# Last pieces by blocks of tokens, norms block by block, and score products between the value pieces of the first attention

## The diff under test

In the first attention, TensorE makes one group of scores after each value piece from the fourth on. The mask is added by a product of two rounded 32-bit tiles instead of two full ones. Each group has softmax buffers of its own, and the banks are dealt out anew. The first three pieces of its output projection go by blocks.

The last three pieces of a stage (two in the feed-forward parts) are multiplied for tokens 0 to 127 first and then for 128 to 255; a new signal `half` tells of the first block. Norms wait for `half` in their first block. The rows of factors of the norms behind the expert layers are fetched during the expert layer, and the turning behind the second expert layer, whose result was not used, is gone. `piece` is as it was.

```diff
+    def last_rows(self, tag, n, banks, parts, ready=None):
+        for tb in range(TB):
+            for j, (xh, xl) in enumerate(parts):
+                if ready and tb == 0:
+                    self.e.wait_ge(*ready(j))
+                last = self.rows_block(n + j, tb, banks, xh, xl, False, j == len(parts) - 1)
+                if tb:
+                    last.then_inc(self.s.used.tick(n + j), 1)
+            if tb == 0:
+                last.then_inc(self.s.half.tick(tag), 1)
+    def product_out(self, tag, n, banks, xh, xl):
+        for k in range(KT - HELD):
+            self.rows(n + k, banks, xh[:, k, :], xl[:, k, :], k == 0, False)
+        self.last_rows(tag, n + KT - HELD, banks, [...])
...
+    def diff_scores(self, g):
+        e.wait_ge(*s.turned_copy(("df_kt", min(g, 1), 1)))
+        if g >= 2:
+            e.wait_ge(*s.heads_s(("df_exp", g - 2)))
+        for m in range(2):
+            for i, h in enumerate(heads):
+                e.matmul(out, d.qt[r, h, tb * P:(tb + 1) * P], d.kt[r, h, 0:n], start=True, stop=False)
+                last = e.matmul(out, t.ident_r[:, :], d.mask_r[:, tb * SEQ:tb * SEQ + n], start=False, stop=True)
...
+        for j in range(KT):          # TensorE, first attention
+            self.rows(begin["diff", "v"] + j, (0, 1, 2, 3), xh[:, j, :], xl[:, j, :], j == 0, j == KT - 1)
+            if j == 3:
+                self.diff_scores(0)
+            if j in (2, 3):
+                tb = j - 2
+                e.wait_ge(*s.heads_v(("df_rot_k", tb)))
+                for n in range(2):
+                    self.turn4(4 + 2 * tb + n, d.k[:, tb, n * HALF:(n + 1) * HALF], ("df_kt", tb, n))
+            if j >= 4:
+                self.diff_scores(j - 3)
+        self.diff_scores(len(DIFF_GROUPS) - 1)
...
+        for j in range(KT):          # VectorE, first attention
+            self.piece(begin["diff", "v"] + j)
+            next(work, None)
+            next(work, None)
+            if j >= 4:
+                self.diff_max(j - 4)
+            if j >= 5:
+                self.diff_weights(j - 5)
...
     def close_first(self, tag, y, close, first_bank, last_piece):
-        e.wait_ge(*s.used(last_piece))
         for tb in range(TB):
+            e.wait_ge(*(s.used(last_piece) if tb else s.half(tag)))
...
-        self.turned_lo(tag, self.t.xt_hi, self.t.xt_lo)
+        if tag != "11":
+            self.turned_lo(tag, self.t.xt_hi, self.t.xt_lo)
...
     def post_norm(self, tag, factor, parts=None):
-        self.inv_rms(tag, n.ss, factor, 2)
         e.wait_ge(*self.k.loaded(tag))
         for tb in range(TB):
+            self.inv_rms(tag, n.ss, factor, 2, (tb,))
...
-        e.wait_ge(*s.used(begin["peer0", "v"] + NKEY - 1))
+        e.wait_ge(*s.act_lo(("pr", 0, EARLY)))
         self.close_rows("01", t.peer[0].close)
...
-        e.wait_ge(*s.used(begin["peer1", "v"] + NKEY - 1))
+        e.wait_ge(*s.act_lo(("pr", 1, EARLY)))
         self.close_rows("11", t.peer[1].close)
```

More of the change, by code:

```diff
@@ L257, in place @@
         d.neg_lam, d.lprod = sb(c, "df_neg_lam", [P, 4]), sb(c, "df_lprod", [P, 2, HD])
-        d.s = [sb(c, f"df_s{i}", [P, 2, HALF]) for i in range(3)]
+        d.s = [sb(c, f"df_s{i}", [P, 2, HALF]) for i in range(len(DIFF_GROUPS))]
         d.at = [sb(c, f"df_at{i}", [P, HALF]) for i in range(2)]
@@ L261, in place @@
         d.ss = sb(c, "df_ss", [P, TB * DIFF_HEADS])
-        d.st = [sb(c, f"df_st{i}", [P, 3, 2, 4]) for i in range(3)]
+        d.st = [sb(c, f"df_st{i}", [P, 3, 2, 4]) for i in range(len(DIFF_GROUPS))]
         d.close = close_tiles(c, "00")
@@ L285, in place @@
                 p.hot_j = [sb(c2, f"hot_j{layer}{i}", [P, N_HOT, P]) for i in range(2)]
-            p.act_hi = [sb(c, f"act_hi{layer}{i}", [P, SEQ], R32) for i in range(2)]
-            p.act_lo = [sb(c, f"act_lo{layer}{i}", [P, SEQ], R32) for i in range(2)]
+            p.act_hi = [sb(c, f"act_hi{layer}{i}", [P, SEQ], R32) for i in range(ACTS)]
+            p.act_lo = [sb(c, f"act_lo{layer}{i}", [P, SEQ], R32) for i in range(ACTS)]
         with ExitStack() as c:
@@ L386 @@
     "used": "TensorE has used a piece of weights, and its products stand in their banks",
+    "half": "the first block of tokens has gone through all pieces of a stage",
     "turned": "TensorE has turned tiles of 128 x 128 into a bank",
@@ L528, in cols, with rows_block @@
         last.then_inc(s.used.tick(n), 1)
+    def rows_block(self, n, tb, banks, xh, xl, first, final):
+        e, bank = self.e, self.t.bank
+        hi, lo = self.t.hi[n % SPLIT], self.t.lo[n % SPLIT]
+        e.wait_ge(*self.s.weights_lo(n))
+        sh, sl = xh[:, tb * P:(tb + 1) * P], xl[:, tb * P:(tb + 1) * P]
+        left, right = bank[banks[2 * tb]][:, :], bank[banks[2 * tb + 1]][:, :]
+        e.matmul(left, sh, hi[:, 0:HALF], start=first, stop=False)
+        e.matmul(right, sh, hi[:, HALF:], start=first, stop=False)
+        e.matmul(left, sh, lo[:, 0:HALF], start=False, stop=False)
+        e.matmul(right, sh, lo[:, HALF:], start=False, stop=False)
+        e.matmul(left, sl, hi[:, 0:HALF], start=False, stop=final)
+        return e.matmul(right, sl, hi[:, HALF:], start=False, stop=final)
     def rows(self, n, banks, xh, xl, first, final):
-        e, s, bank = self.e, self.s, self.t.bank
-        hi, lo = self.t.hi[n % SPLIT], self.t.lo[n % SPLIT]
-        e.wait_ge(*s.weights_lo(n))
         for tb in range(TB):
[L536 to L544, removed]
+            last = self.rows_block(n, tb, banks, xh, xl, first, final)
+        last.then_inc(self.s.used.tick(n), 1)
     def product_rows(self, n, banks, xh, xl):
@@ L598, in diff @@
         for j in range(KT):
-            if j == 0:
-                e.wait_ge(*s.evac(("df_q", 1)))
-            self.rows(begin["diff", "k"] + j, (4, 5, 2, 3), xh[:, j, :], xl[:, j, :], j == 0, j == KT - 1)
+            self.rows(begin["diff", "k"] + j, (4, 5, 6, 7), xh[:, j, :], xl[:, j, :], j == 0, j == KT - 1)
             if j == 6:
[L603 to L608, removed]
@@ L609, in diff @@
-        for j in range(KT):
[L610 to L620, removed]
@@ L623, in diff @@
+        self.diff_scores(len(DIFF_GROUPS) - 1)
         e.wait_ge(*s.evac(("df_v", 1)))
-        for g, step in in_step(len(DIFF_GROUPS), 7):
+        for g, step in in_step(len(DIFF_GROUPS), 2):
             tb, n, heads = DIFF_GROUPS[g]
             if step == 0:
[L627 to L634, removed]
@@ L637, in diff @@
                     e.wait_ge(*s.heads_s(("df_at", g - 2)))
-                last = self.turn_weights(bank[4 + g % 2], d.s[g % 3][:, 0, :])
+                last = self.turn_weights(bank[g % 2], d.s[g][:, 0, :])
                 last.then_inc(s.heads_t.tick(("df_turned", g)), 1)
-            elif step == 5:
+            else:
                 e.wait_ge(*s.heads_s(("df_at", g)))
@@ L643, in diff @@
                     e.wait_ge(*s.heads_s(("df_o", g - 2)))
-                last = self.weigh(bank[6 + g % 2], d.at[g % 2], tb, heads,
+                last = self.weigh(bank[2 + g % 2], d.at[g % 2], tb, heads,
                                   lambda h, kb: d.v[:, kb, h * P:(h + 1) * P], False)
                 last.then_inc(s.heads_t.tick(("df_weighed", g)), 1)
-        self.turn_split("df_ot", d.o, lambda tb: s.heads_v(("df_normed", tb)))
-        e.wait_ge(*s.turned_lo(("df_ot", 1, 1)))
-        self.product_rows(begin["diff", "o"], (4, 5, 6, 7), d.ot_hi, d.ot_lo)
+        self.turn_split("df_ot", d.o, lambda tb: s.heads_v(("df_normed", tb)), 4)
+        n = begin["diff", "o"]
+        for tb in range(TB):
+            e.wait_ge(*s.turned_lo(("df_ot", tb, 1)))
+            for j in range(SPLIT):
+                last = self.rows_block(n + j, tb, (0, 1, 2, 3), d.ot_hi[:, j, :], d.ot_lo[:, j, :], j == 0, False)
+                if tb:
+                    last.then_inc(s.used.tick(n + j), 1)
+        for j in range(SPLIT, KT - HELD):
+            self.rows(n + j, (0, 1, 2, 3), d.ot_hi[:, j, :], d.ot_lo[:, j, :], False, False)
+        self.last_rows("00", n + KT - HELD, (0, 1, 2, 3), [(d.ot_hi[:, j, :], d.ot_lo[:, j, :]) for j in range(KT - HELD, KT)])
     def expert_scores(self, layer, h):
@@ L718, in peer @@
         for i in range(NKEY):
-            e.wait_ge(*s.act_lo(("pr", layer, i)))
-            self.rows(v + i, (0, 1, 2, 3), p.act_hi[i % 2], p.act_lo[i % 2], i == 0, i == NKEY - 1)
+            if i < NKEY - HELD:
+                e.wait_ge(*s.act_lo(("pr", layer, i)))
+                self.rows(v + i, (0, 1, 2, 3), p.act_hi[i % ACTS], p.act_lo[i % ACTS], i == 0, False)
+        self.last_rows(f"{layer}1", v + NKEY - HELD, (0, 1, 2, 3),
+                       [(p.act_hi[i % ACTS], p.act_lo[i % ACTS]) for i in range(NKEY - HELD, NKEY)],
+                       lambda j: s.act_lo(("pr", layer, NKEY - HELD + j)))
     def stick(self):
@@ L1096, in turned_hi, with turned_copy @@
                     s.turned_hi.tick((tag, tb, n)), 1)
-    def turned_copy(self, tag, dst, bank_of, scale):
```

(154 more changed lines are left out.)

128 lines of the change are left out of this document (43 added, 85 removed).

## The computation

```python
for layer in range(DEPTH):                 # first block
    if layer < N_A_LAYERS:
        mix = _diff_attention(x, w_qkv_a[layer], w_o_a[layer], ...)
    else:
        mix = _stick_breaking(x, w_q_b[j], w_o_b[j], k_sb, v_sb)
    x = _layer_norm(DEEPNORM_ALPHA * x + mix, ln_g[layer, 0], ln_b[layer, 0])
    ffn = _peer(x, peer_w_q[layer], peer_sub_keys[layer], peer_u[layer], peer_v[layer])
    x = _layer_norm(DEEPNORM_ALPHA * x + ffn, ln_g[layer, 1], ln_b[layer, 1])

# inside _diff_attention, 8 heads of 2 x 64 for q and k, 128 for v
mask = key_chunk[None, :] <= (t // CHUNK)[:, None]
s = jnp.einsum('bhmqd,bhmkd->bhmqk', qblk, kh) * scale
p = jax.nn.softmax(jnp.where(mask, s, -jnp.inf), axis=-1)
a = p[:, :, 0] - lam * p[:, :, 1]
o = jnp.einsum('bhqk,bhkd->bhqd', a, vh)
o = rms_norm per head, then o @ w_o

# second block, each part
h = h + 0.5 * rms_norm(swiglu(rms_norm(h, g[0]), w_in, w_out), g[1])
```

## Baseline

| what | value |
|---|---|
| time, 3 runs | 3528.98 us median (3527.24 to 3556.51) |
| profiled execution: its time, its span | 3551.79 us, 3550.0 us |
| TensorE busy | 3181.8 us, 90% of the span |
| VectorE, ScalarE busy | 2265.4 us (64%), 1728.9 us (49%) |
| chain that ended last | TensorE 83%, VectorE 10%, ScalarE 4%, issue 2%, DMA 2% |
| mean granted TensorE clock | 0.945 |
| k pieces, 45.0 to 72.0 us | TensorE busy 24.61 us, clock 1.00 |
| v pieces, 72.0 to 98.6 us | TensorE busy 24.59, VectorE 16.62 us, clock 1.00 |
| 98.6 to 142.0 us, attention | TensorE busy 40.50, VectorE 9.92, ScalarE 8.49 us, clock 0.56 |
| first o piece of the first attention | starts at 189.72 us |

### One profiled run, no edit

The page is one execution under the profiler, slowest core; times in us unless marked ns, Lnnn a source line. Parts: engine busy times, 40 slices in busy tenths (PEclk is TensorE's granted clock), DMA queues, the critical chain, the costliest instruction groups (busy, mean ns, idle before and its releaser), DMA issues.

```text
span 3550.0 us, 53943 instructions
## 1 busy us (share of the span) xinstructions
PE 3181.8 (90%) x20556; PEld 2861.2 (81%) x20556; DVE 2265.4 (64%) x4017; ACT 1728.9 (49%) x2978; POOL 27.2 (1%) x52
## 2 busy tenths in 40 slices
PE   7889987899998989977999997978888898998797
PEld 6579987888887779977988886967687797986697
DVE  4359989756665559989766665557555555555554
ACT  3245567645553544577544554445333444443443
POOL 0000000000000000000000000000000000000000
PEclk9689999999998899999999998989899898997899
DMA  5035532355554145522455554533100454551354
GB/s 182 24 113 179 188 116 84 126 189 193 193 195 170 54 143 184 185 97 89 145 189 195 192 193 146 187 132 123 40 1 31 165 185 152 187 190 69 101 190 137
DMA packets 136928, 501.78 MB, mean 141 GB/s; under 512 B 15328, under 2 KB 15344, under 8 KB 136416
## 3 DMA queue, kind: packets, MB, share of 16 engines
q1 hardware_dynamic: 131040, 477.16, 39.4%
q0 software_dynamic: 5632, 21.17, 1.8%
HBM read 497.22 MB, written 1.05 MB: 140 GB/s over the span
## 4 chain that ended last, share of the span: by engine, by line
PE 83%; DVE 10%; ACT 4%; issue 2%; DMA 2%; POOL 0%; ACTq 0%; DVEq 0%; POOLq 0%; SPq 0%
PE bank L525 12%; PE bank L527 12%; PE bank L526 12%; PE bank L538 5%; PE bank L543 5%; PE bank L541 5%; PE bank L539 5%; PE bank L540 5%; PE bank L542 5%; PE bank L711 2%; PE bank L575 2%; PE bank L576 2%; DVE hot_j L1845 2%; PE bank L961 1%; PE bank L971 1%
## 5 line engine op out<-in xcount | busy, mean ns | idle before, releaser
L1581 DVE TENSOR_TENSOR w_lo<-w_raw,w_hi 128x1024 fp32r<-128x1024 f32 x910 | 1113.1, 1224 | 630.1 <-ACT w_hi L1086 621.7
L1086 ACT ACTIVATE w_hi<-w_raw 128x1024 fp32r<-128x1024 f32 x910 | 955.9, 1051 | 363.1 <-PE bank L527 180.8
L525 PE MATMUL bank<-xt_hi,w_hi 128*128 128x256 f32 x3872 | 1100.4, 284 | 25.0 <-DVE xt_lo L1591 13.5
L526 PE MATMUL bank<-xt_lo,w_hi 128*128 128x256 f32 x3872 | 1088.2, 281 | 0.0
L527 PE MATMUL bank<-xt_hi,w_lo 128*128 128x256 f32 x3872 | 1087.9, 281 | 0.0
L525 PEld LDWEIGHTS bank<-xt_hi,w_hi 128*128 128x128 f32 x3872 | 735.4, 190 | 34.7 <-DVE xt_lo L1591 16.9
L526 PEld LDWEIGHTS bank<-xt_lo,w_hi 128*128 128x128 f32 x3872 | 735.3, 190 | 3.7
L527 PEld LDWEIGHTS bank<-xt_hi,w_lo 128*128 128x128 f32 x3872 | 735.0, 190 | 0.0
L711 PE MATMUL bank<-hot_i,hot_j 128*128 128x128 f32 x1024 | 141.6, 282 | 93.1 <-DVE hot_j L1845 92.7
L711 PEld LDWEIGHTS bank<-hot_i,hot_j 128*128 128x128 f32 x1024 | 125.7, 193 | 104.1 <-DVE hot_j L1845 104.1
L538 PE MATMUL bank<-w_hi,act_hi 128*128 128x512 f32 x512 | 199.4, 389 | 2.7 <-DVE act_lo L1871 2.7
(11 more groups left out here) (438 smaller groups left out, 4506.5 us busy)
## 6 DMA issues: line engine op xcount, KB each, us to landing
w_raw<-in_peer_u SPq DMA_DIRECT2D x256, 512.0 KB, 3.2
w_raw<-in_peer_v SPq DMA_DIRECT2D x256, 512.0 KB, 3.2
w_raw<-in_ffn_in SPq DMA_DIRECT2D x176, 512.0 KB, 3.3
w_raw<-in_ffn_out SPq DMA_DIRECT2D x88, 512.0 KB, 4.3
w_raw<-in_w_qkv SPq DMA_DIRECT2D x24, 512.0 KB, 3.5
w_raw<-in_peer_q SPq DMA_DIRECT2D x16, 512.0 KB, 3.2
w_raw<-in_rw_rk SPq DMA_DIRECT2D x16, 512.0 KB, 3.2
w_raw<-in_kv_k SPq DMA_DIRECT2D x12, 512.0 KB, 3.2
```

Source lines behind the costliest of these rows:

```text
L525: e.matmul(out, wh, xh[:, k, :], start=k == 0, stop=False)
L526: e.matmul(out, wh, xl[:, k, :], start=False, stop=False)
L1086: e.activation(self.t.hi[m % SPLIT][:, :], self.t.raw[m % RAW][:, :], ACT.Copy).then_inc(s.weights_hi.tick(m), 1)
L1581: e.tensor_tensor(t.lo[m % SPLIT][:, :], t.raw[m % RAW][:, :], t.hi[m % SPLIT][:, :].bitcast(F32), ALU.subtract).then_inc(s.weights_lo.tic ...
```

## On the chip

Run time went down by 1.0%.

The changed kernel took 3507.91 us (median of 5, 3488.42 to 3509.12); the kernel before, beside it, 3531.94 us (median of 5, 3527.24 to 3556.51). The ratio is 0.9896, 95% interval [0.9849, 0.9943]. Timed a second time, beside other runs of the kernel before, it was 0.9856 [0.9809, 0.9904]. The two profiled executions spanned 3550.0 and 3486.6 us; a part of these 63 us, as will be seen, is not the change's.

A forecast was written before the change was run, and what follows sets the result against it. TensorE, 90% busy, was taken to bound the kernel. Gains of 45 + 4 (first attention) + 20 (stage ends) = 69 us off 3529 gave 3460, taken as 3463 us for small stalls, range 3435 to 3492.

The forecast's parts named there:

- the stage ends: Ten ends where a stage's norm runs on VectorE: early norms, early factor rows and the dropped turning save about 20 us together.
- the value phase of the first attention: First attention, value pieces with scores between: VectorE bounds it at about 6.5 us a piece, 45 us for the phase.
- The attention's term: First attention, k pieces' end to first o piece: 73 us for 118, gaining 45, plus 4 from fewer bank-eviction waits.
- Its tail of 28 us: First attention, left after the value phase: three groups' weights, squares, two norms and turning, about 28 us.
- The masks: First attention: mask products by rounded tiles fall to a few us; scores and masks together took 62 us before.
- The scores: First attention: score products laid between value pieces run at full clock and fall to about 17 us.
- the early signal: Stage ends: `half` brings little, as the next stage's second piece is prepared first; norms behind attentions gain nothing or lose 1 us.
- The second expert layer's end: The 8.3 us row fetch goes, about 5 us come back; dropped turning with the next norm by blocks gives 5 more.
- Behind the first expert layer: End of the first expert layer: the early factor rows save about 3 us.
- the four feed-forward ends: Norms behind feed-forward parts, run block by block, gain about 2 us each, 8 in all.
- four waits of about 12 us: TensorE waits of about 12 us each, among which the forecast placed the norms behind feed-forward parts.
- The forecast's way to the other side: Slower case: clock near 0.56 through the mixed value phase costs about 25 us, ten slower ends 50; 3535 us, chance slower 0.01.

## Review

### Why the prediction was wrong

The forecast was 3463 us, 69 us under the kernel before: 49 from the first attention and 20 from the stage ends. The kernel did get faster, but measured 3507.91 us against 3531.94 (ratio 0.9896 [0.9849, 0.9943]), and 0.9856 in a second timing.

**Main cause of the outcome.** The rebuilt first attention gives most of the gain. Its first output piece starts at 154.7 us instead of 189.7, 35 us sooner. With all stage ends put back the kernel still ran at 0.9883 [0.9844, 0.9921] of the one before, 41 us less. The ends add about 14 us in the traces: that much shorter are the changed kernel's other stages together, the stick-breaking attention left out, than those of the kernel with the ends put back. The times of whole kernels do not show these 14. Together that is 49, and the two timings of the whole change, 37 and 51 us by their ratios, lie below and above it.

**The step that failed: the value phase of the first attention.** The attention's term was 49 us, and 35 came. The forecast had VectorE bound the value phase, 45 us long with scores at full clock, and 28 us behind it: 73 us from the end of the k pieces. Measured were 86: 49.9 for the phase, 9.6 for the last group of scores, which runs behind the last value piece and was left out of the sum, and 26.2 behind that. TensorE bounded the phase: it was busy 49.09 of 49.90 us, VectorE 29.40. The granted clock was 0.86 there, but the clock is not the whole of it: with full masks, at a clock of 1.00, TensorE was busy all 22 us of a window in this phase and VectorE 13.1. The forecast never summed TensorE's own work. Its tail of 28 us was sized rightly.

**What was right in it, and why.** The masks fell as forecast in direction, from 31.3 us to 12.5 and not to a few. The scores fell from 30.9 to 20.8 us, not to 17. What makes the place between value pieces worth something is the clock, not overlap with VectorE. With all scores behind the value pieces TensorE was busy throughout at a clock of 0.50 to 0.60; scores and masks took 45.9 us instead of 33.3, and the output piece started at 165.2 us, 10.5 later. So of the 35 us about 10.5 are the place's. The other 24.5 came with the scores behind as well: the masks' 15.4 (31.3 to 15.9 us, both at about half clock) and TensorE's waits for banks being evicted, 11.7 us before and none there, less some 4 us that the products of weights and values took longer (8.4 us before, 12.4 there). Form and place do not simply add: with full masks between the value pieces the output piece starts 3.7 to 5.6 us sooner than with rounded ones.

**The stage ends: 20 forecast, about 14 in the traces.**
- That the early signal brings little behind the attentions was right, and the reason too. Both engines prepare the second piece of the next stage before the norm, and this waits for the last piece but one. Behind the stick-breaking attention the norm started 1.05 us after the last product, where it used to start with it, and TensorE waited 6.9 us for the first turning, before 5.8. With only the last piece by blocks the norm started 0.3 us before the last product's end, the wait was 5.5 us, and the kernel ran at 0.9798 [0.9762, 0.9835]. Holding three pieces is thus a cost there, of which 1.36 us an end is shown.
- The second expert layer's end was right: 26.2 us between the last product and the turning fell to 15.7, where 10 were forecast. The early factor rows (8.34 us of fetching off the chain) and the dropped turning did it. Behind the first expert layer TensorE's wait for the first turning fell from 9.6 to 6.8 us, where 3 were forecast.
- Of the 8 us at the four feed-forward ends about 3 came, all at the last one. The first end takes 9.2 us from the last product to the updated tokens before and 9.4 after; at the second and third TensorE waits 12.5 us before and 12.7 after. Norms do go block by block, but at the first end ScalarE starts to square 1.1 us late, behind a `hi` and a 1.28 us table load that used to lie ahead of the last product. At the last end nothing is left to prepare: the squares start 2.7 us before the last product's end, and 18.6 us behind it became 14.9. The forecast had taken these ends to be among four waits of about 12 us; of those four one lies behind a feed-forward part (12.5 us), the others behind the second expert layer (6.6), the RWKV mix (15.1) and the window attention (15.2).

**The base.** The forecast read differences off a profile whose own execution took 3551.79 us, and set them against the median 3528.98. The kernel before measured 3531.94, 3547.24 and 3550.89 in three sets. So the sum was about 20 us too large (14 in the attention, 6 at the ends), and the rest of the miss is the base and the spread of executions. An execution has 11 to 12 us more or less by the clock in the scores of each of two attentions that the change hardly touches. A range of plus and minus 28 us round a total with two such terms and an oversized sum was too narrow on its upper side.

The forecast's way to the other side, a clock near 0.56 through the mixed phase, did not come: it was 0.86.

### What to carry to other kernels

Before a product is laid between others, sum TensorE's own work in the phase, at the granted clock of the rows, and count what is left behind the loop. A signal that lets a norm start early is worth nothing while the engines that run it have a wait for a later piece ahead of it in their own order, and holding buffers longer delays that wait; the same signal gave 3.6 us at the one end where nothing was left to prepare. Where the profiled execution is not the median, first find the stages in which executions differ, and judge a change by the stages that it touches.

### What the runs showed of the hardware

TensorE's granted clock fell while the engine was busy without a gap. In the stick-breaking attention before, it was at its lower level (0.50, 1.2 GHz) with 20.00 of 20.00 us busy, and in the changed kernel's trace at 1.00 (2.4 GHz) in the same part of the stage, with the same kinds of products and the same busy time. What the engine made before it fell were full 32-bit score products in a row: they start at 1176.1 us there, and the clock is low from 1178.7 to 1206.0. Of eight traces with the same score products in this stage, five have such a stretch of 27 us and three have none. With weight pieces between the score products of the first attention it fell less (0.84 to 0.92 from 96 to 118 us, against 0.60 with the same products in a row). The Trainium skill, in "TensorE: Matmul & The Clock Gate", section "What's actually happening", says that the clock is set by how busy TensorE has been recently. No busy time in these rows tells the two cases apart, so the traces do not agree with that as the only cause, unless something counts that the rows do not.

In the first attention the clock went with form and place of the masks:

| masks | scores between value pieces | scores in a row behind them |
|---|---|---|
| full tiles | 1.00 from 82 to 128 us (2 traces) | 0.56 from 98.6 to 142 us (kernel before) |
| rounded tiles | 0.76 in four traces (82 to 96 us); 0.84 and 0.80 in one, 0.92 and 0.70 to 0.71 in three (96 to 118, 118 to 128 us) | 0.60 and 0.50 (96 to 118, 118 to 128 us) |

From 82 to 96 us TensorE was busy 14.00 of 14.00 us with either form. The longer form was the quicker one in the mixed phase: 19.0 us of masks instead of 12.5, and the first output piece 3.7 to 5.6 us sooner than in the two traces of the changed kernel. Why rounded masks let the clock fall stays open; no run tells the products' kind from the changed rhythm of the stretch.
